# Three row slots and five value slots in the expert gathers of a decoder step, with the steps written out

## Chip, cores and metric

One core of a Trainium2 chip. The time is the device time in microseconds of one execution; lower is better. The kernel before has a median of 2864.75 us over 3 runs (2856.69 to 2865.66).

## What is computed

One inference step of a decoder layer, in float32, for 256 prompt tokens and 32 sample tokens with D = 2048 channels. The first part is a chain of dense products with convolutions and a layer norm. The second part is PEER, a layer of 16384 small experts, and it is the part that the change touches:

```python
q = (ub @ w_q).reshape(PEER_BLOCK, N_PEER_HEADS, 2, D_SUBKEY)
s = jnp.einsum('thpk,hpnk->thpn', q, sub_keys)
v, i = lax.top_k(s, TOPK)                       # 16 best of 128 keys, on two sides
cand = v[:, :, 0, :, None] + v[:, :, 1, None, :]
sc, pos = lax.top_k(cand, TOPK)                 # 16 experts of each token and head
...
act = gelu(einsum('td,tkd->tk', ub, peer_u[eid]))   # a dot with a gathered row of 2048
out = einsum('tk,tkd->td', g * act, peer_v[eid])    # a sum of gathered rows of 2048
```

Each token has 8 heads with 16 experts, and each expert has one row of peer_u and one of peer_v, 8 KB each. They lie in HBM and are fetched by indirect DMAs (gathers).

## The kernel before

The dense products fill the first half of the time: TensorE multiplies weight blocks of 512 columns that SyncE loads, while ScalarE and VectorE split them into a high and a low part. POOL (GpSimd) issues the transfers of the modulation weights there. None of that changes.

The PEER part works in 18 **steps**. A step is one head of a tile of 128 tokens: steps 0 to 7 are the first prompt tile, steps 8 and 9 the sample tile (four heads at once, 32 tokens each), steps 10 to 17 the second prompt tile. For each of its 16 experts per token, one gather of 128 rows x 8 KB (1 MiB) fetches the u rows and one the v rows. In step s:

- **POOL** issues u(s, k) and v(s-1, k) in turn, k from 0 to 15: `gather_u` (L470) and `gather_v` (L477), called by `step`. v runs one step behind u, since its weights are known only when all dots of its step are done. POOL is a queue: a gather that waits holds back all behind it.
- **VectorE** makes a dot of each u row (`step`, L1760), which overwrites the row, and signals `dot_done`. After dot 8 it works out the experts of the next step (`route`: `candidates` and `choose`, L1637 to L1685) and signals `idx_ready`. After dot 15 `weigh` (L1746 to L1749) forms the weights out of gelu and softmax, for which it waits for ScalarE. At the first step of a new tile `take_sum` and at the next one the pieces of `finish` complete the output of the tile before, between the dots.
- **ScalarE** turns each weight into a diagonal matrix (L1190).
- **TensorE** multiplies it with the v row (`add_experts`, L853) and signals `v_done`; the sums of a tile stay in PSUM.

Rows land in two **rings** of slots in SBUF. `uRing` has four slots; u(s, k) goes to slot k % 4 and waits until dot k-4 of the same count is done. `vRing` has four slots; v(s, k) waits until TensorE has used the v row four before it:

```python
at_least_apart(pool, dot_done, TOPK * s + k - 3)
...
at_least_apart(pool, v_done, TOPK * s + k - 3)
```

In step 0 only three u slots are used (`FIRST_RING`, `first_slot`), because the fourth, `uRing[3]`, holds the tokens' vectors u2 of that step. It is free for rows when ScalarE has copied u2 elsewhere (`u2_taken` at 2). Step 0 is made beside the last dense product, with no v rows. After step 17 no u rows are left: the last 16 v rows (`last_row`, L521) use the four v slots and three of the u slots, and VectorE adds half of them (L1853), TensorE the other half (L878).

On POOL the steps from 2 on are a loop with two steps in its body; on TensorE the middle steps of a tile are a loop (L869); on VectorE steps 2 to 7 and 12 to 15 are loops of two steps. There the waits compare with registers, and `at_least_apart` puts an empty instruction behind each. VectorE's time in a dot is the same whichever slot is used.

## Time and profile before

| | |
|---|---|
| median of 3 runs | 2864.75 us (2856.69 to 2865.66) |
| profiled execution | 2863.96 us |
| its span, first to last instruction | 2862.2 us |
| TensorE busy | 2398.7 us (84%), mean granted clock 0.979 |
| VectorE busy | 1741.0 us (61%) |
| ScalarE busy | 655.1 us (23%) |
| POOL busy | 856.9 us (30%) |
| moved by DMA | 910.30 MB, mean 318 GB/s over the span |
| gathers (software queue) | 713.34 MB with the other POOL transfers |

Busy shares are averages over two halves with different limits. "Waits" say for each engine which event ended its idle time; the timeline shows instructions in order with the idle time before them in brackets. A dot whose idle time was ended by a DMA starts when its row has landed, so the starts of dots and of TensorE's v products show when gathers land. The duration of a gather on POOL is the time in which POOL writes its descriptors, not the transfer.

### The profile page before, as it was taken

The page shows a single profiled execution, that of the slowest core. Times are in us where ns is not written, and L with a number is a line of the kernel's source. Part 1 is how long each engine was busy: PE and PEld are TensorE (multiplying, and loading weights), DVE is VectorE, ACT ScalarE, POOL GpSimd, SP SyncE. Part 2 cuts the span into 40 slices and gives each one's busy share as a digit, 9 for nine tenths or more (in the row PEclk, how much of TensorE's full clock was granted, in tenths as well). Part 3 has the DMA queues.
Part 4 walks back from the last instruction along what each step waited for, and adds up shares of the span by engine and source line. Part 5 has one row for each costly group of instructions (what it writes and reads, how often), then busy time and mean ns, then how long its engine had stood idle before and what let it go on. Part 6 is the DMA issues. An engine that isn't in the chain of part 4 may idle for free.

```text
span 2862.2 us, 36942 instructions
## 1 busy us (share of the span) xinstructions
PE 2398.7 (84%) x13736; PEld 1680.2 (59%) x13736; DVE 1741.0 (61%) x3162; ACT 655.1 (23%) x911; POOL 856.9 (30%) x798
## 2 busy tenths in 40 slices
PE   5899999999998999998977777777777777777775
PEld 2599999999998999997833222222222222222222
DVE  2258768768688654546765555555575655555545
ACT  1132333333332453336320111110011101110011
POOL 3311110010110000000363545454343545454442
PEclk9899999999999999998999999999999999999998
DMA  8977785786775545543899999999999999999997
GB/s 276 348 245 270 234 272 189 241 273 196 236 257 182 177 142 168 169 156 100 324 420 422 422 421 422 422 422 422 422 422 421 394 421 422 421 422 421 422 422 287
DMA packets 209533, 910.30 MB, mean 318 GB/s; under 512 B 18629, under 2 KB 18629, under 8 KB 134149
## 3 DMA queue, kind: packets, MB, share of 16 engines
q0 software_dynamic: 111776, 713.34, 61.8%
q1 hardware_dynamic: 97611, 194.98, 21.2%
q8 instruction: 95, 1.56, 0.2%
q14 instruction: 51, 0.42, 0.0%
HBM read 902.09 MB, written 7.86 MB: 318 GB/s over the span
## 4 chain that ended last, share of the span: by engine, by line
PE 51%; DMA 35%; DVE 7%; issue 5%; POOL 2%; ACT 1%; POOLq 0%; DVEq 0%; SPq 0%; ACTq 0%
DMA vRing<-in_peer_v,idxV 23%; PE ps L605 13%; PE ps L609 13%; PE ps L607 12%; DMA uRow<-in_peer_u,idxU 8%; PE ps L853 6%; DMA modRing<-in_w_mod 2%; PE ps L630 2%; DVE uRow L1760 2%; PE ps L580 1%; POOL uRow L470 1%; POOL vRing L477 1%; DVE acc L1392 1%; DMA raw<-in_w_in 1%; PE ps L541 0%
## 5 line engine op out<-in xcount | busy, mean ns | idle before, releaser
L853 PE MATMUL ps<-vRing,diag 128*128 128x512 f32 x2176 | 1007.0, 606 | 354.3 <-DMA vRing<-in_peer_v,idxV 330.5
L853 PEld LDWEIGHTS ps<-vRing,diag 128*128 128x128 f32 x2176 | 394.9, 191 | 961.5 <-issue 846.2
L605 PE MATMUL ps<-actH,wH 128*128 128x288 f32 x2816 | 851.3, 302 | 26.9 <-DVE actL L1291 17.0
L607 PE MATMUL ps<-actL,wH 128*128 128x288 f32 x2816 | 836.3, 297 | 0.0
L609 PE MATMUL ps<-actH,wL 128*128 128x288 f32 x2816 | 833.6, 296 | 0.0
L1319 DVE TENSOR_TENSOR wL<-raw,wH 128x1024 fp32r<-128x1024 f32 x352 | 428.6, 1222 | 356.6 <-ACT wH L900 355.0
L605 PEld LDWEIGHTS ps<-actH,wH 128*128 128x128 f32 x2816 | 533.4, 189 | 57.9 <-issue 43.9
L900 ACT ACTIVATE wH<-raw 128x1024 fp32r<-128x1024 f32 x352 | 372.3, 1060 | 725.8 <-PE ps L609 682.6
L609 PEld LDWEIGHTS ps<-actH,wL 128*128 128x128 f32 x2816 | 535.6, 190 | 0.0
L607 PEld LDWEIGHTS ps<-actL,wH 128*128 128x128 f32 x2816 | 534.5, 190 | 0.1
L477 POOL DMA_INDIRECT vRing<-in_peer_v,idxV x272 | 329.5, 1211 | 480.2 <-PE ps L853 438.9
L1760 DVE SCALAR_TENSOR_TENSOR uRow<-uRow,u2Last 128x2048 f32<-128x2048 f32 x128 | 292.2, 2291 | 237.6 <-DMA uRow<-in_peer_u,idxU 234.2
L470 POOL DMA_INDIRECT uRow<-in_peer_u,idxU x272 | 333.4, 1226 | 216.0 <-DVE uRow L1760 130.8
L1760 DVE SCALAR_TENSOR_TENSOR uRow<-uRow,u2First 128x2048 f32<-128x2048 f32 x112 | 255.6, 2291 | 214.9 <-DMA uRow<-in_peer_u,idxU 211.1
L435 POOL DMA_DIRECT2D restRing<-in_w_mod x128 | 90.9, 712 | 492.1 <-PE ps L630 481.5
L1392 DVE SCALAR_TENSOR_TENSOR acc<-gluP,wAg,acc 128x256 f32<-128x256 f32 x480 | 228.9, 477 | 0.0
L1182 ACT ACT_TABLE_LOAD x18 | 23.1, 1283 | 859.8 <-DVE uRow L1760 859.7
L1392 DVE SCALAR_TENSOR_TENSOR acc<-gluS,wAg,acc 128x32 f32<-128x32 f32 x480 | 117.1, 244 | 0.0
L1760 DVE SCALAR_TENSOR_TENSOR uRow<-uRow,ps 128x2048 f32<-128x2048 f32 x32 | 72.8, 2285 | 50.9 <-DMA uRow<-in_peer_u,idxU 50.0
L458 POOL DMA_DIRECT2D out_new_a_prompt<-outA x1 | 0.5, 526 | 315.3 <-ACT outB L1089 315.3
L1190 ACT ACTIVATE diag<-ident,wts 128x128 f32<-128x128 f32 x288 | 86.1, 387 | 13.3 <-DVE wts L1749 11.8
L580 PE MATMUL ps<-modRing,siluC 128*32 128x512 f32 x256 | 45.1, 787 | 36.0 <-DMA modRing<-in_w_mod 35.9
(229 smaller groups left out, 1136.1 us busy)
## 6 DMA issues: line engine op xcount, KB each, us to landing
raw<-in_w_in SPq DMA_DIRECT2D x224, 512.0 KB, 4.3
restRing<-in_w_mod POOLq DMA_DIRECT2D x128, 512.0 KB, 5.4
modRing<-in_w_mod POOLq DMA_DIRECT2D x64, 512.0 KB, 8.0
raw<-in_w_b_out SPq DMA_DIRECT2D x32, 512.0 KB, 3.7
raw<-in_w_a_out SPq DMA_DIRECT2D x32, 512.0 KB, 3.6
raw<-in_w_o SPq DMA_DIRECT2D x32, 512.0 KB, 3.6
raw<-in_w_q SPq DMA_DIRECT2D x32, 512.0 KB, 4.5
uRow<-in_peer_u,idxU POOLq DMA_INDIRECT x288, 16.4
```

The costliest lines, as they stand in the source:

```text
L435: pool.dma_start(restRing[:, v % MRING], w_mod_v[:, k:k + 2, col:col + 512])\
L470: pool.indirect_dma_start(uRing[k % 4][:, :], None, peer_u, bass.IndirectOffsetOnAxis(ap=idxU[:, par_, k:k + 1], axis=0))\
L477: pool.indirect_dma_start(vRing[:, k % 4, :], None, peer_v, bass.IndirectOffsetOnAxis(ap=idxV[:, par_, k:k + 1], axis=0))\
L605: nc.tensor.matmul(out, wh, actH[:, kc, :], start=(kc == 0), stop=False, skip_group_check=True)
L607: nc.tensor.matmul(out, wh, actL[:, kc, :], start=False, stop=False, skip_group_check=True)
L609: mm = nc.tensor.matmul(out, wl, actH[:, kc, :], start=False, stop=(kc == NCH - 1), skip_group_check=True)
L853: mm = nc.tensor.matmul(ps[:, 4 + n, :], diag[:, k, :], vRing[:, k % 4, n * 512:(n + 1) * 512], start=(first and k == 0), stop=True, skip_ ...
L900: nc.scalar.activation(wH[:, u % RING], raw[:, u % RING], ACT.Copy).then_inc(hi_ready, 1)
L1190: nc.scalar.activation(diag[:, k, :], ident[:, :], ACT.Copy, scale=wts[:, par_, k:k + 1]).then_inc(diag_ready, 1)
L1319: V.tensor_tensor(wL[:, u % RING], raw[:, u % RING], wH[:, u % RING].bitcast(F32), ALU.subtract).then_inc(lo_ready, 1)
L1392: chain.link(V.scalar_tensor_tensor(out=out, in0=src, scalar=w, in1=out, op0=ALU.mult, op1=ALU.add))
L1760: V.scalar_tensor_tensor(out=row, in0=row, scalar=1.0, in1=u2_of(t), op0=ALU.mult, op1=ALU.mult, accum_out=dots[:, par_, k:k + 1]).then_in ...
```

## The change

There are three u slots (`uRing[0]` to `uRing[2]`) and five v slots (the four of `vRing` and `uRing[3]`) in all steps. Slots and semaphore counts follow from a running number n = 16 s + k, in `u_place` and `v_place`. u(s, k) now waits for dot n-3, v(s, k) for the v row n-5. v(0, 4), the first in the shared slot, waits for all dots of step 0. The last 16 v rows use five v slots and two u slots. The loops of the steps on POOL, TensorE and VectorE are written out, with constant waits.

The order of POOL's queue stays the same, u and v in turn. uRow_115 to uRow_118 are the four slots of `uRing`, idxU and idxV the experts' numbers. Before, in the first half of step 1:

```order
L470 DMA uRow_118<-in_peer_u,idxU 128x2048 [waits dot_done,u2_taken]
L477 DMA vRing<-in_peer_v,idxV 128x2048
L470 DMA uRow_115<-in_peer_u,idxU 128x2048 [waits dot_done]
L477 DMA vRing<-in_peer_v,idxV 128x2048 [waits v_done]
L470 DMA uRow_116<-in_peer_u,idxU 128x2048 [waits dot_done]
L477 DMA vRing<-in_peer_v,idxV 128x2048 [waits v_done]
L470 DMA uRow_117<-in_peer_u,idxU 128x2048 [waits dot_done]
```

The same place (k from 3) in the changed kernel:

```order
L479 DMA uRow_116<-in_peer_u,idxU 128x2048 [waits dot_done]
L487 DMA vRing<-in_peer_v,idxV 128x2048
L479 DMA uRow_117<-in_peer_u,idxU 128x2048 [waits dot_done]
L487 DMA uRow_118<-in_peer_v,idxV 128x2048 [waits dot_done]
L479 DMA uRow_115<-in_peer_u,idxU 128x2048 [waits dot_done]
L487 DMA vRing<-in_peer_v,idxV 128x2048 [waits v_done]
L479 DMA uRow_116<-in_peer_u,idxU 128x2048 [waits dot_done]
```

uRow_118 has become a slot for values, and a u row returns to its slot after three u rows.

POOL's tail, the last 16 v rows. Before:

```order
L521 DMA vRing<-in_peer_v,idxV 128x2048 [waits v_done,idxv_ready]
L521 DMA vRing<-in_peer_v,idxV 128x2048 [waits v_done] x3
L521 DMA uRow_116<-in_peer_v,idxV 128x2048 [waits dot_done]
L521 DMA uRow_117<-in_peer_v,idxV 128x2048 [waits dot_done]
L521 DMA uRow_118<-in_peer_v,idxV 128x2048 [waits dot_done]
```

In the changed kernel:

```order
L517 DMA vRing<-in_peer_v,idxV 128x2048 [waits v_done,idxv_ready]
L517 DMA vRing<-in_peer_v,idxV 128x2048 [waits v_done]
L517 DMA uRow_118<-in_peer_v,idxV 128x2048 [waits v_done]
L517 DMA vRing<-in_peer_v,idxV 128x2048 [waits v_done] x2
L517 DMA uRow_116<-in_peer_v,idxV 128x2048 [waits dot_done]
L517 DMA uRow_117<-in_peer_v,idxV 128x2048 [waits dot_done]
```

The first five wait for TensorE instead of the first four, and the two behind them for VectorE instead of three.

The diff:

```diff
--- before.py
+++ after.py
@@ -289,7 +289,7 @@
         idx_ready = sem("idx_ready")
         idxv_ready = sem("idxv_ready")
         u_in = [sem(f"u_in{k}") for k in range(4)]
-        v_in = [sem(f"v_in{k}") for k in range(4)]
+        v_in = [sem(f"v_in{k}") for k in range(5)]
         dot_done = sem("dot_done")
         act_done = sem("act_done")
         wts_ready = sem("wts_ready")
@@ -319,21 +319,29 @@
         def group(c, lo=0, hi=N):
             return ps[:, bass.ds(bank_set(c), 4), lo:hi]
 
-        FIRST_RING = 3
-        OVER = [1, 1, 2, -4]
-
-        def first_slot(k):
-
-            return (k + 2) % FIRST_RING
-
-        LAST_RING = 7
+        U_RING, V_RING, LAST_RING = 3, 5, 7
+
+        def u_place(s, k):
+
+            n = TOPK * s + k
+            return uRing[n % U_RING][:, :], u_in[n % U_RING], 16 * (n // U_RING + 1)
+
+        def v_slot(n):
+            return vRing[:, n, :] if n < 4 else uRing[3][:, :]
+
+        def v_place(s, k):
+
+            n = TOPK * s + k
+            return v_slot(n % V_RING), v_in[n % V_RING], 16 * (n // V_RING + 1)
 
         def last_row(k):
 
             n = k % LAST_RING
-            if n < 4:
-                return vRing[:, n, :], v_in[n], 16 * (4 * (STEPS - 1) + k // LAST_RING + 1)
-            return uRing[n - 3][:, :], u_in[n - 3], 16 * (4 * STEPS + OVER[n - 3] + k // LAST_RING + 1)
+            if n < V_RING:
+                slot, landed, count = v_place(STEPS - 1, n)
+                return slot, landed, count + 16 * (k // LAST_RING)
+            m = n - V_RING + 1
+            return uRing[m][:, :], u_in[m], 16 * ((TOPK * STEPS - m + U_RING - 1) // U_RING + k // LAST_RING + 1)
 
         def raw_count(c, u):
 
@@ -464,56 +472,44 @@
             pool.wait_ge(new_out, 16 * (3 + DEC_B))
             nc.gpsimd.iota(iota[:, :], pattern=[[1, NCAND]], base=0, channel_multiplier=0).then_inc(const_ready, 1)
 
-            def gather_u(s, par_, k):
-
-                at_least_apart(pool, dot_done, TOPK * s + k - 3)
-                pool.indirect_dma_start(uRing[k % 4][:, :], None, peer_u,
-                                        bass.IndirectOffsetOnAxis(ap=idxU[:, par_, k:k + 1], axis=0))\
-                    .then_inc(u_in[k % 4], 16)
-
-            def gather_v(s, par_, k):
-
-                at_least_apart(pool, v_done, TOPK * s + k - 3)
-                pool.indirect_dma_start(vRing[:, k % 4, :], None, peer_v,
-                                        bass.IndirectOffsetOnAxis(ap=idxV[:, par_, k:k + 1], axis=0))\
-                    .then_inc(v_in[k % 4], 16)
-
-            def step(s, par_, second=False):
-
-                at_least_apart(pool, idx_ready, s + 1)
-                for k in range(TOPK):
-                    if second and k < FIRST_RING:
-                        pool.wait_ge(dot_done, TOPK + k - 2)
-                    if second and k == FIRST_RING:
-                        pool.wait_ge(u2_taken, 2)
-                    gather_u(s, par_, k)
-                    if k == 0:
-                        if second:
-                            pool.wait_ge(scores_out, 1 + len(SCORE_ROUNDS))
-                        at_least_apart(pool, idxv_ready, s)
-                    gather_v(s - 1, 1 - par_, k)
-
+            def gather_u(s, k):
+
+                at_least(pool, dot_done, TOPK * s + k - U_RING + 1)
+                slot, landed, _ = u_place(s, k)
+                pool.indirect_dma_start(slot, None, peer_u,
+                                        bass.IndirectOffsetOnAxis(ap=idxU[:, s % 2, k:k + 1], axis=0))\
+                    .then_inc(landed, 16)
+
+            def gather_v(s, k):
+
+                at_least(pool, v_done, TOPK * s + k - V_RING + 1)
+                slot, landed, _ = v_place(s, k)
+                pool.indirect_dma_start(slot, None, peer_v,
+                                        bass.IndirectOffsetOnAxis(ap=idxV[:, s % 2, k:k + 1], axis=0))\
+                    .then_inc(landed, 16)
 
             pool.wait_ge(side_out, 3)
             pool.wait_ge(act_lo, 16)
-            pool.wait_ge(idx_ready, 1)
-            for k in range(TOPK):
-                at_least(pool, dot_done, k - FIRST_RING + 1)
-                pool.indirect_dma_start(uRing[first_slot(k)][:, :], None, peer_u,
-                                        bass.IndirectOffsetOnAxis(ap=idxU[:, 0, k:k + 1], axis=0))\
-                    .then_inc(u_in[first_slot(k)], 16)
-
-            step(1, 1, second=True)
-            with pool.Fori(1, STEPS // 2) as i:
-                step(2 * i, 0)
-                step(2 * i + 1, 1)
+            for s in range(STEPS):
+                pool.wait_ge(idx_ready, s + 1)
+                for k in range(TOPK):
+                    gather_u(s, k)
+                    if k == 0 and s > 0:
+                        if s == 1:
+                            pool.wait_ge(u2_taken, 2)
+                            pool.wait_ge(scores_out, 1 + len(SCORE_ROUNDS))
+                        pool.wait_ge(idxv_ready, s)
+                    if s > 0:
+                        if s == 1 and k == V_RING - 1:
+                            pool.wait_ge(dot_done, TOPK)
+                        gather_v(s - 1, k)
             pool.wait_ge(idxv_ready, STEPS)
             for k in range(TOPK):
                 slot, landed, n = last_row(k)
-                if k < 4:
-                    pool.wait_ge(v_done, TOPK * (STEPS - 1) + k - 3)
+                if k < V_RING:
+                    pool.wait_ge(v_done, TOPK * (STEPS - 1) + k - V_RING + 1)
                 elif k < LAST_RING:
-                    pool.wait_ge(dot_done, TOPK * (STEPS - 1) + 10 + k)
+                    pool.wait_ge(dot_done, TOPK * STEPS)
                 elif (k - LAST_RING) % 2 == 1:
                     pool.wait_ge(v_done, TOPK * (STEPS - 1) + (k - LAST_RING) // 2 + 1)
                 else:
@@ -848,9 +844,10 @@
                     if beside and k == 14:
                         turn_samples()
                     pe.wait_ge(diag_ready, TOPK * s + k + 1)
-                    pe.wait_ge(v_in[k % 4], 16 * (4 * s + k // 4 + 1))
+                    slot, landed, count = v_place(s, k)
+                    pe.wait_ge(landed, count)
                     for n in range(4):
-                        mm = nc.tensor.matmul(ps[:, 4 + n, :], diag[:, k, :], vRing[:, k % 4, n * 512:(n + 1) * 512],
+                        mm = nc.tensor.matmul(ps[:, 4 + n, :], diag[:, k, :], slot[:, n * 512:(n + 1) * 512],
                                               start=(first and k == 0), stop=True, skip_group_check=True)
                     mm.then_inc(v_done, 1)
 
@@ -866,7 +863,7 @@
                 at_least(pe, f_free, t)
                 add_experts(a, True, beside=(t == 0))
                 if b - a > 1:
-                    with pe.Fori(a + 1, b) as s:
+                    for s in range(a + 1, b):
                         add_experts(s, False)
                 if t < 2:
                     add_experts(b, False)
@@ -1714,8 +1711,8 @@
             def first_dot(k):
                 if k == 0:
                     dve.wait_ge(u2_taken, 1)
-                dve.wait_ge(u_in[first_slot(k)], 16 * (k // FIRST_RING + 1))
-                row = uRing[first_slot(k)][:, :]
+                row, landed, count = u_place(0, k)
+                dve.wait_ge(landed, count)
                 V.scalar_tensor_tensor(out=row, in0=row, scalar=1.0, in1=uRing[3][:, :], op0=ALU.mult, op1=ALU.mult,
                                        accum_out=dots[:, 0, k:k + 1]).then_inc(dot_done, 1)
 
@@ -1755,8 +1752,8 @@
                 chain.restart()
                 for k in range(TOPK):
 
-                    at_least_apart(dve, u_in[k % 4], 16 * (4 * s + k // 4 + 1 + OVER[k % 4]))
-                    row = uRing[k % 4][:, :]
+                    row, landed, count = u_place(s, k)
+                    dve.wait_ge(landed, count)
                     V.scalar_tensor_tensor(out=row, in0=row, scalar=1.0, in1=u2_of(t),
                                            op0=ALU.mult, op1=ALU.mult,
                                            accum_out=dots[:, par_, k:k + 1]).then_inc(dot_done, 1)
@@ -1832,11 +1829,11 @@
                 step(t, a + 1, 1, pieces=finish(t - 1) if t > 0 else ())
                 chain.restart()
                 if t == 0:
-                    with dve.Fori(0, (b - a - 1) // 2) as i:
+                    for i in range((b - a - 1) // 2):
                         step(t, a + 2 + 2 * i, 0)
                         step(t, a + 3 + 2 * i, 1)
                 if t == 2:
-                    with dve.Fori(0, (b - a - 3) // 2) as i:
+                    for i in range((b - a - 3) // 2):
                         step(t, a + 2 + 2 * i, 0)
                         step(t, a + 3 + 2 * i, 1)
                     step(t, b - 1, 0)
```

## Rows read from the trace of the kernel before

**Rows 1.** The page: what moved in 40 equal slices, and the instruction queues

```profile
GB/s 276 348 245 270 234 272 189 241 273 196 236 257 182 177 142 168 169 156 100 324 420 422 422 421 422 422 422 422 422 422 421 394 421 422 421 422 421 422 422 287
...
q8 instruction: 95, 1.56, 0.2%
...
q14 instruction: 51, 0.42, 0.0%
```

**Rows 2.** Windows: busy per engine; last three: PE clock, DMA share, GB/s

```profile
1720.00:1740.00 20.00, 14.80 (x33) 5.75 (x32) 17.75 (x52) 0.00 (x0) 7.89 (x6) 1.00 1.01 421
...
2080.00:2100.00 20.00, 14.71 (x32) 5.75 (x32) 19.72 (x20) 5.24 (x12) 10.40 (x9) 1.00 1.01 421
```

**Rows 3.** Waits: who waited for whom, us in total, times, longest

```profile
DVE uRow L1760 <- DMA uRow<-in_peer_u,idxU: 495.3, 196, 4.5
...
POOL vRing L477 <- PE ps L853: 438.9, 180, 7.1
...
POOL uRow L470 <- DVE uRow L1760: 130.8, 25, 10.0
```

**Rows 4.** VectorE's timeline, steps 4, 5: start, duration, [idle before <- its end]

```profile
1719.99 2.29 DVE L1760 SCALAR_TENSOR_TENSOR uRow<-uRow,u2First 128x2048 f32<-128x2048 f32 x1 [2.68 <-DMA uRow<-in_peer_u,idxU]
...
1731.42 2.28 DVE L1760 SCALAR_TENSOR_TENSOR uRow<-uRow,u2First 128x2048 f32<-128x2048 f32 x1
...
1733.63 2.29 DVE L1760 SCALAR_TENSOR_TENSOR uRow<-uRow,u2First 128x2048 f32<-128x2048 f32 x1
...
1739.90 2.29 DVE L1760 SCALAR_TENSOR_TENSOR uRow<-uRow,u2First 128x2048 f32<-128x2048 f32 x1 [1.77 <-DMA uRow<-in_peer_u,idxU]
...
1761.60 2.29 DVE L1760 SCALAR_TENSOR_TENSOR uRow<-uRow,u2First 128x2048 f32<-128x2048 f32 x1 [0.45 <-DVE ex L1747]
...
1764.79 2.29 DVE L1760 SCALAR_TENSOR_TENSOR uRow<-uRow,u2First 128x2048 f32<-128x2048 f32 x1 [0.81 <-DMA uRow<-in_peer_u,idxU]
```

**Rows 5.** POOL in order of time, the same route

```profile
1723.40 0.94 POOL L470 DMA_INDIRECT uRow<-in_peer_u,idxU  x1 [0.30 <-issue]
...
1726.91 0.94 POOL L477 DMA_INDIRECT vRing<-in_peer_v,idxV  x1 [2.57 <-PE ps L853]
...
1734.48 2.24 POOL L470 DMA_INDIRECT uRow<-in_peer_u,idxU  x1 [6.63 <-DVE uRow L1760]
```

**Rows 6.** POOL, then VectorE, in step 0: gathers with an empty queue

```profile
1406.97 1.68 POOL L502 DMA_INDIRECT uRow<-in_peer_u,idxU  x1 [8.02 <-DVE uRow L1719]
...
1410.32 2.75 POOL L502 DMA_INDIRECT uRow<-in_peer_u,idxU  x1 [1.67 <-DVE uRow L1719]
...
1413.18 2.29 DVE L1719 SCALAR_TENSOR_TENSOR uRow<-uRow,uRow 128x2048 f32<-128x2048 f32 x1 [0.92 <-DMA uRow<-in_peer_u,idxU]
...
1417.79 2.29 DVE L1719 SCALAR_TENSOR_TENSOR uRow<-uRow,uRow 128x2048 f32<-128x2048 f32 x1 [2.31 <-DMA uRow<-in_peer_u,idxU]
...
1420.94 2.29 DVE L1719 SCALAR_TENSOR_TENSOR uRow<-uRow,uRow 128x2048 f32<-128x2048 f32 x1 [0.85 <-DMA uRow<-in_peer_u,idxU]
```

**Rows 7.** VectorE and POOL at the first change of tile

```profile
2072.86 2.29 DVE L1760 SCALAR_TENSOR_TENSOR uRow<-uRow,ps 128x2048 f32<-128x2048 f32 x1 [2.67 <-DMA uRow<-in_peer_u,idxU]
...
2084.77 2.33 POOL L470 DMA_INDIRECT uRow<-in_peer_u,idxU  x1 [3.92 <-DVE uRow L1760]
```

**Rows 8.** TensorE and POOL at the second change of tile

```profile
2238.77 3.67 PE L853 MATMUL ps<-vRing,diag 128*128 128x512 f32 x8 [1.30 <-DMA vRing<-in_peer_v,idxV]
...
2254.14 2.31 POOL L470 DMA_INDIRECT uRow<-in_peer_u,idxU  x1 [9.98 <-DVE uRow L1760]
...
2270.27 3.67 PE L853 MATMUL ps<-vRing,diag 128*128 128x512 f32 x8 [1.68 <-DMA vRing<-in_peer_v,idxV]
```

**Rows 9.** POOL, TensorE and VectorE in the tail

```profile
2803.94 1.85 POOL L521 DMA_INDIRECT vRing<-in_peer_v,idxV  x1 [3.44 <-PE ps L853]
...
2810.50 3.67 PE L878 MATMUL ps<-vRing,diag 128*128 128x512 f32 x8 [1.88 <-DMA vRing<-in_peer_v,idxV]
...
2813.65 2.35 DVE L1853 SCALAR_TENSOR_TENSOR uRow<-uRow,wts,uRow 128x2048 f32<-128x2048 f32 x1 [3.98 <-DMA uRow<-in_peer_v,idxV]
```

## The prediction

> **What bounds the kernel now.** I read the page's 40 slices first, then windows, then the waits, then the instructions of one step in order of time. The slices show two halves [rows 1]: from the twentieth slice on (about 1430 us) the transfers run at 420 to 424 GB/s, with one slice at 394, until the last slice. In that half 16 u rows and 16 v rows of 1 MiB are gathered in each step. A window with a route (1720 to 1740) and one with the first change of tile (2080 to 2100) both show a DMA share of 1.01 and 421 GB/s [rows 2]. So the stream of gathers sets the end; an engine matters only if it makes the stream run dry. The waits agree: VectorE (495.3 us) and TensorE (330.5 us) wait for transfers, and POOL, which issues the gathers, waits mostly for TensorE to free a v slot (438.9 us, 180 times) and rarely for VectorE to free a u slot (130.8 us, 25 times, at most 10.0) [rows 3]. Each of those 25 is a place where the u ring is the limit, and the change makes this ring shorter.
>
> **How a stall of VectorE looks.** Rows [4, 5] are one step. A dot that waits for DMA starts when its row lands: dots 8 and 12 start at 1719.99 and 1739.90, so eight gathers land in 19.91 us, 2.49 us each. After dot 8 VectorE chooses the next step's experts (the route) and starts dot 9 only at 1731.42; it ends as dot 10 starts, at 1733.63. POOL issues u12 at 1723.40 and v12 at 1726.91, then waits 6.63 us for dot 9, because u13 goes into the slot of u9. It takes 2.24 us instead of the usual 0.94: it ends at 1736.72, some 0.8 us after dot 10, which runs meanwhile (1733.63 + 2.29 = 1735.92).
>
> How late may a gather be issued? Where nothing is queued in front of it, the time from the end of its POOL instruction to the use of the row is 1413.18 - 1408.65 = 4.53, 1417.79 - 1413.07 = 4.72 [rows 6] and 2810.50 - 2805.79 = 4.71 us [rows 9]. I take 4.65. Then u13, issued by 1736.72, could be there at 1741.37; its turn in the stream is 1739.90 + 4.98 = 1744.88. So four slots have 3.5 us to spare in each route. That is why no gap shows.
>
> **The change, part by part.**
>
> (1) Three u slots. Now u12 is the gather that waits for dot 9, and all behind it in POOL's queue, v12 too, waits with it. It is issued when u13 was, by 1736.72, so it lands at 1741.37; its turn is 1739.90. The stream stops for **1.47 us**. The fifth v slot doesn't help: POOL takes u and v strictly in turn. After a stop the next gathers also come late: in the trace the second one is 3.15 us behind the first instead of 2.49, twice (1420.94 - 1417.79 and 2813.65 - 2810.50) [rows 6, 9]: 0.66 us. At the second change of tile the stream is interrupted just once and twelve gathers take 2270.27 - 2238.77 = 31.50 us instead of 29.87 [rows 8]: 1.6 us. I take 0.9 us, nearer to the two single cases. So 2.4 us a route; bounds 1.32 (4.5 us of latency, no after-effect) and 3.1 (4.72 and 1.6). Steps 1 to 16 have a route each: **16 x 2.4 = 38.4 us** (21 to 50).
>
> A rule speaks against the first part of this. In the row a gather that overlaps a dot lasts until 0.8 us after the dot's end. By the Trainium skill, "SBUF — State Buffer", section "Who interferes with whom", copies, casts and tensor_scalar can lock GpSimd out, while a tensor_tensor with two inputs was not seen to stall a DMA. Read onto these dots it would let u12 be issued at once; that is the second rival below.
>
> (2) The turn of a step. There dot 0 starts late, at 1761.60 [rows 4], for the weights. With three slots u3 of that step waits for it: free at 1763.9 (a dot lasts 2.29 us), issued at the latest behind dot 1, which starts at 1764.79, so by 1767.9 (2.29 and 0.8 us later), landing at 1772.6. Its turn is seven u rows after u12, 1739.90 + 7 x 4.98 = 1774.7. Covered with 2.1 us to spare. If that cover is smaller than I think, each step pays again (third rival).
>
> (3) The changes of tile. At the first, VectorE has the tile's sum to take before dot 0 of step 9; the gather held by it ended at 2084.77 + 2.33 = 2087.10, which gives 2091.8. Its turn with three slots is eight gathers after the row of the dot at 2072.86, 2092.8 [rows 7]: nothing, by 1.0 us. At the second change POOL waits 9.98 us for dot 0 of step 11 and issues u4 at 2254.14 [rows 8], until 2256.45; it lands at 2261.1. Its turn is nine gathers behind the v row that TensorE begins at 2238.77: 2261.2, so it is just in time. With three slots this is u3, whose turn is 4.98 us earlier: **+5.0 us**.
>
> (4) Steady state. u(n) is issued when dot n-3 is done, not when TensorE frees a v slot. Both gathers (0.94 us each) fit into VectorE's pause between dots (4.98 less 2.29), and a row lands some 11 us after its issue (three u rows, 14.9, less the dot and the issue). That is above 4.65 by far: nothing.
>
> (5) The start. u3 of step 1 waits for dot 0 of that step, and v0 also for ScalarE's copy of u2 (u2_taken). The first has about the slack of (2); in the trace that copy has ended before POOL comes to v0. Nothing. v4's wait for the last dot of step 0 is long over.
>
> (6) The tail. Today v3 of the last step waits for TensorE, is issued at 2803.94 and lands 0.6 us late, the one behind it 0.7 us later still [rows 9]. With five v slots v3 waits for one v row less (five microseconds earlier); v4 is the one issued at 2803.94, by 2805.8, and lands in time. The dots that v5 and v6 wait for are over by then. **-1.4 us**.
>
> (7) Loops written out. TensorE gets ten more bodies of 64 matmuls, POOL about 400 rows, VectorE about 280. Waits on constants replace waits on registers; both lie beside the stream. Fetching the code does not: the page counts 95 + 51 instruction packets for 2 MB [rows 1]. An estimate from these: some 2000 instructions of 64 bytes or more, 0.15 MB, are 0.4 us at 422 GB/s if spread evenly; but a packet of 16 KB on one of 16 engines (26 GB/s) can hold a gather up by 0.6 us, so ten to twelve could cost 7. I take **+2 us**.
>
> Sum: 38.4 + 5.0 - 1.4 + 2 = +44 us. The profiled execution took 2863.96 us (its span 2862.2, 1.8 us around it), 0.8 below the median of 2864.75, so it stands for the runs. **Forecast 2908 us.** About 0.3% (8.6 us) is what a measurement of this kernel can tell from no change.
>
> **Rivals.**
>
> *Faster or not slower: nothing runs dry and the stream's own losses go.* The Trainium skill, "Runtime: NRT & Kernel Launch", section "Instruction fetch mechanics", says that taken branches force fetches and that kernels do better written out. As a mechanism here: loop turns and register waits delay issues; without them and with five v slots, the 1.6 us of the second change of tile and the 1.4 us of the tail go. What else the stream lost: 207 gathers from dot 8 at 1719.99 to 2238.77 took 4.0 us more than 2.487 each, of which 2.5 is the 1 MiB output of tile 0, and 216 from 2270.27 to 2810.50 took 3.0 more, 0.6 of it in the tail [rows 4, 8, 9]: 3.9 us. In all 6.9: 2857 us. It decides only if a late gather needs less than 3.2 us (4.65 - 1.47) from its issue to its landing. No row shows less than 4.5. Chance 3%.
>
> *No difference: POOL isn't held by dot 10.* Then u12 is issued at 1734.48 + 0.94 = 1735.42 and lands at 1740.07, 0.17 us late: 16 x 0.2 = 3 us, the second change of tile costs 3.5 (2254.14 + 0.94 + 4.65 = 2259.7 against 2256.2), plus 2, less 1.4: 2871 us. Against it: a gather beside a dot took 2.24 and 2.31 us [rows 5, 8]. Chance 7%.
>
> *Much slower: the stream stops twice a step.* If the turn of a step also starves it (slack 2.1 us, worked out from one step) or if the thinner queue loses 1% of its rate in the 1400 us, 15 to 25 us come on top: 2923 to 2935 us. The slack is positive in the rows. Chance 12%.
>
> The forecast itself, one stop a route: 78%. Its bounds: 21 + 5.0 - 1.4 + 0.4 = +25 (2889) and 50 + 6 - 1.4 + 7 = +62 (2926). The range that leaves out 2 in 10 is 2884 to 2929: below it lie the first two rivals, above it half of the last. Slower by over 0.3%: 90%; within 0.3%: 7%; faster: 3%.
>
> **What would show it.** In the changed profile a step lasts about 82 us instead of 79.6 (32 gathers of 2.49); POOL's wait for VectorE before u rows is by far the longest of its waits, the one for TensorE is near nothing; in the route the gather held back is u12, it lasts over 2 us, and dot 12 starts about 21.4 us after dot 8 instead of 19.9; the windows of the routes fall to about 0.97 of DMA share or some 400 GB/s and the others stay at 422. TensorE's and VectorE's busy times don't change. I am wrong if dot 12 stays at 19.9 us after dot 8 (then latency or POOL's hold was misread), if windows without a route lose rate (then the queue is too thin), or if a second gap stands at the turn of the step.

## The result and the profile after

The changed kernel takes **2906.29 us** (median of 4 runs, 2900.21 to 2911.55), the kernel before 2865.2 us (4 runs, 2856.69 to 2867.6): a ratio of **1.0148**, with a 95% interval of 1.0119 to 1.0177. The forecast was 2908 us. The profiled execution took 2907.31 us, with a span of 2905.4 us, which is 43.2 us more than before.

The page of the changed kernel, the lines that answer to [rows 1], with the busy times of its first part ahead:

```profile
PE 2424.9 (83%) x13736; PEld 1692.3 (58%) x13736; DVE 1740.9 (60%) x3162; ACT 655.2 (23%) x911; POOL 825.3 (28%) x798
...
GB/s 277 340 256 269 233 268 205 231 265 178 258 233 202 166 146 166 166 112 199 345 406 405 406 415 412 404 405 406 414 415 404 369 405 408 403 405 408 407 422 302
...
q8 instruction: 106, 1.74, 0.2%
...
q14 instruction: 57, 0.47, 0.0%
```

Where [rows 1] had 420 to 422 in all slices from the 21st to the last but one, with one of 394, there is now 403 to 415, with one of 369; a slice of 73 us holds most of a step of 82. Only the next to last slice, in the last step, which has no route, still reads 422. VectorE's busy time is that of before (1741.0 there), so no work was added; the time between the work grew. TensorE's is not that of before: 2424.9 against 2398.7 us for the same 13736 instructions.

Windows of 20 us over one and a half steps (busy time and count per engine; the last three columns are TensorE's granted clock, the DMA share and GB/s; the windows without a line here read 1.01 or 1.02):

```profile
1720.00:1740.00 20.00, 14.80 (x34) 5.84 (x33) 15.09 (x48) 0.00 (x0) 5.01 (x6) 1.00 1.01 422
1740.00:1760.00 20.00, 14.67 (x30) 5.92 (x29) 10.18 (x11) 0.00 (x0) 14.06 (x10) 0.91 0.90 359
1760.00:1780.00 20.00, 14.97 (x34) 5.76 (x32) 9.73 (x13) 7.96 (x21) 9.43 (x8) 1.00 1.01 422
...
1820.00:1840.00 20.00, 12.79 (x23) 5.07 (x23) 11.85 (x12) 0.00 (x0) 12.38 (x8) 0.85 0.91 357
```

Of these windows only those behind a route lose rate; the others run at 421 to 423 GB/s. A loss spread over all windows would have meant a queue that is too thin; this is one gap. The waits say for whom:

```profile
POOL uRow L479 <- DVE uRow L1757: 657.5, 195, 14.3
DVE uRow L1757 <- DMA uRow<-in_peer_u,idxU: 545.1, 202, 5.0
```

POOL waited for VectorE 25 times in [rows 3] and now 195 times. Its 180 waits for TensorE before a v row are gone: the view has line 487 only with "issue" and one wait of 1.4 us for ScalarE in step 1. That long total proves nothing by itself, since most of the 195 are covered. The route shows which one is not. VectorE's timeline (start, duration, idle before and what ended it) has of step 4 the dots 8, 9, 10, 12, 13 and 14:

```profile
1726.73 2.29 DVE L1757 SCALAR_TENSOR_TENSOR uRow<-uRow,u2First 128x2048 f32<-128x2048 f32 x1 [2.66 <-DMA uRow<-in_peer_u,idxU]
...
1738.16 2.28 DVE L1757 SCALAR_TENSOR_TENSOR uRow<-uRow,u2First 128x2048 f32<-128x2048 f32 x1
...
1740.37 2.28 DVE L1757 SCALAR_TENSOR_TENSOR uRow<-uRow,u2First 128x2048 f32<-128x2048 f32 x1
...
1748.20 2.29 DVE L1757 SCALAR_TENSOR_TENSOR uRow<-uRow,u2First 128x2048 f32<-128x2048 f32 x1 [3.33 <-DMA uRow<-in_peer_u,idxU]
...
1754.32 2.29 DVE L1757 SCALAR_TENSOR_TENSOR uRow<-uRow,u2First 128x2048 f32<-128x2048 f32 x1 [3.82 <-DMA uRow<-in_peer_u,idxU]
...
1759.29 2.29 DVE L1757 SCALAR_TENSOR_TENSOR uRow<-uRow,u2First 128x2048 f32<-128x2048 f32 x1 [2.67 <-DMA uRow<-in_peer_u,idxU]
```

And POOL in the same route: u11, u12, v12, u13.

```profile
1729.30 0.94 POOL L479 DMA_INDIRECT uRow<-in_peer_u,idxU  x1 [2.78 <-DVE uRow L1757]
...
1740.72 2.74 POOL L479 DMA_INDIRECT uRow<-in_peer_u,idxU  x1 [9.24 <-DVE uRow L1757]
1743.77 1.92 POOL L487 DMA_INDIRECT vRing<-in_peer_v,idxV  x1 [0.30 <-issue]
1745.99 0.94 POOL L479 DMA_INDIRECT uRow<-in_peer_u,idxU  x1 [0.30 <-issue]
```

Dot 12 starts 1748.20 - 1726.73 = 21.47 us after dot 8 (19.91 in [rows 4], 21.4 forecast), because u12 was issued only once dot 9 was done and, beside dots 10 and 11, took 2.74 us to write: it ends at 1743.46 and is used 4.74 us later. Dot 13 comes another 6.12 us on, where 4.97 is the stream's own pace: 1.56 + 1.15 = 2.7 us for this route.

The whole difference, worked out from the landings of all 576 gathers as the trace has them (excess over 2.486 us each, so that a saturated stream has none; a step counts from its first landing to the first of the next step):

| stretch | before | after | difference | forecast |
|---|---|---|---|---|
| first landing of step 1, and step 1 outside its route | 1434.64, +3.7 | 1429.90, +7.9 | -0.5 | 0 |
| 16 routes, from u12 to six gathers on | 0.7 | 38.6 | **+37.9** | +38.4 |
| second change of tile (step 11 outside its route) | 2.5 | 9.3 | **+6.8** | +5.0 |
| tail | 1.4 | 0 | -1.5 | -1.4 |
| all other steps together | | | +0.5 | +2 (code) |
| last gather landed | 2841.07 | 2884.29 | **+43.2** | +44 |

At the second change of tile, after, TensorE's timeline:

```profile
2267.57 5.24 PE L859 MATMUL ps<-fin,fold 128*32 128x512 f32 x8 [2.55 <-DVE fin L1775]
2275.18 10.57 PE L850 MATMUL ps<-vRing,diag 128*128 128x512 f32 x24 [2.37 <-DVE fin L1777]
```

and POOL's, where u3 now waits:

```profile
2277.83 2.81 POOL L479 DMA_INDIRECT uRow<-in_peer_u,idxU  x1 [14.33 <-DVE uRow L1757]
```

The wait of 9.98 us in [rows 8] has become 14.33.

### The profile page after: what moved, and what is told of

It reads as the page before. It is cut to its first block, busy times and chain, and to the rows that moved or that the text cites. A ratio compares the mean times of both kernels' runs of the same rounds, so it can differ in the third digit from the quotient of the medians.

```text
span 2905.4 us, 35509 instructions
## 1 busy us (share of the span) xinstructions
PE 2424.9 (83%) x13736; PEld 1692.3 (58%) x13736; DVE 1740.9 (60%) x3162; ACT 655.2 (23%) x911; POOL 825.3 (28%) x798
## 4 chain that ended last, share of the span: by engine, by line
PE 44%; DMA 31%; DVE 15%; POOL 6%; issue 3%; ACT 1%; DVEq 0%; POOLq 0%; SPq 0%; ACTq 0%
DMA uRow<-in_peer_u,idxU 27%; PE ps L601 13%; PE ps L605 12%; PE ps L603 12%; DVE uRow L1757 7%; POOL uRow L479 4%; PE ps L626 2%; DMA modRing<-in_w_mod 2%; DMA vRing<-in_peer_v,idxV 2%; POOL vRing L487 2%; PE ps L576 1%; DVE acc L1389 1%; DVE onehot L1674 1%; DVE onehot L1677 1%; DVE eidF L1680 1%
## 5 line engine op out<-in xcount | busy, mean ns | idle before, releaser
L850 PE MATMUL ps<-vRing,diag 128*128 128x512 f32 x1744 | 828.9, 621 | 306.3 <-DMA vRing<-in_peer_v,idxV 287.4
L850 PEld LDWEIGHTS ps<-vRing,diag 128*128 128x128 f32 x1744 | 326.4, 197 | 805.4 <-issue 777.7
L479 POOL DMA_INDIRECT uRow<-in_peer_u,idxU x288 | 346.1, 1202 | 808.6 <-DVE uRow L1757 657.5
L487 POOL DMA_INDIRECT vRing<-in_peer_v,idxV x218 | 252.4, 1158 | 71.1 <-issue 69.7
L850 PE MATMUL ps<-uRow,diag 128*128 128x512 f32 x432 | 202.5, 613 | 67.9 <-DMA uRow<-in_peer_v,idxV 65.3
L850 PEld LDWEIGHTS ps<-uRow,diag 128*128 128x128 f32 x432 | 79.7, 194 | 188.3 <-issue 181.8
```

The source lines that it names most:

```text
L479: pool.indirect_dma_start(slot, None, peer_u, bass.IndirectOffsetOnAxis(ap=idxU[:, s % 2, k:k + 1], axis=0))\
L487: pool.indirect_dma_start(slot, None, peer_v, bass.IndirectOffsetOnAxis(ap=idxV[:, s % 2, k:k + 1], axis=0))\
L850: mm = nc.tensor.matmul(ps[:, 4 + n, :], diag[:, k, :], slot[:, n * 512:(n + 1) * 512], start=(first and k == 0), stop=True, skip_group_ch ...
```

## The experiments

Each was timed beside the kernel before on the same chip; e1 to e4 were measured together, so were e5 to e8, and e9 to e11.

| run | made from | median us | before us | ratio (95%) |
|---|---|---|---|---|
| e1 loops written out | before | 2863.11 | 2860.02 | 1.0006 (0.9991 to 1.0021) |
| e2 three and four slots | after | 2912.13 | 2860.02 | 1.0190 (1.0163 to 1.0216) |
| e3 values first | after | 2910.7 | 2860.02 | 1.0182 (1.0156 to 1.0208) |
| e4 pause after dot 9 | after | 2909.65 | 2860.02 | 1.0176 (1.0150 to 1.0202) |
| e5 route split | after | 2867.91 | 2861.61 | 1.0023 (1.0013 to 1.0034) |
| e6 route +1.9 us | before | 2862.39 | 2861.61 | 1.0003 (0.9988 to 1.0017) |
| e7 route +5.2 us | before | 2910.52 | 2861.61 | 1.0165 (1.0134 to 1.0195) |
| e8 one value ahead | after | 2872.53 | 2861.61 | 1.0037 (1.0023 to 1.0051) |
| e9 two values ahead | after | 2891.54 | 2858.9 | 1.0118 (1.0096 to 1.0140) |
| e10 two short pauses | after | 2885.4 | 2858.9 | 1.0108 (1.0083 to 1.0133) |
| e11 split and ahead | after | 2871.13 | 2858.9 | 1.0042 (1.0028 to 1.0056) |

**e1: the loops alone.** The kernel before, rings 4 and 4, with only the loops over the steps written out.

```diff
-            with pool.Fori(1, STEPS // 2) as i:
+            for i in range(1, STEPS // 2):
...
-                    with pe.Fori(a + 1, b) as s:
+                    for s in range(a + 1, b):
...
-                    with dve.Fori(0, (b - a - 1) // 2) as i:
+                    for i in range((b - a - 1) // 2):
```

> The kernel before with only its step loops on POOL, TensorE and VectorE written out; the rings stay at four and four slots. Theory (the time is lost where three u slots run dry in each route): no route loses anything, so 2863 to 2868 us, and dot 12 starts 19.9 us after dot 8. Rival (written-out code costs, by its fetches through the full transfer engines or by stalls at new code): a good part of the 41 us shows here, 2880 us or more. Third reading (loop turns cost today): below 2860 us.

1.0006: no difference. Its instruction queues moved 106 and 57 packets, as those of the changed kernel do, against 95 and 51 [rows 1]. So the written-out code costs nothing that can be measured, nor does it gain, and the 41 us belong to the rings.

**e2: three and four.** The changed kernel without its fifth v slot.

```diff
-        U_RING, V_RING, LAST_RING = 3, 5, 7
+        U_RING, V_RING, LAST_RING = 3, 4, 7
...
```

The counts of the tail and the wait for the last dot of step 0 are adapted to it.

> The changed kernel with four value slots instead of five; the last slot lies idle except for u2 and the tail. Theory (POOL takes u and v in turn, so the fifth value slot can't help while the u ring blocks): within 3 us of the changed kernel, 2904 to 2911 us, the tail giving up its 1.5 us. Rival (five value slots do save something in each step, so three u slots alone are worse): 2915 us or more.

The loss stays: 1.0190 against 1.0148 for three and five, with intervals that overlap a little, and the profiled spans are alike (2904.6 and 2905.4 us). In the routes its landings lose 38.2 us, those of three and five 38.6. So the fifth v slot does nothing for the routes. It shows in the tail, where the landings of three and four lose 2.8 us and those of three and five none. The median of 2912.13 us lies 1 us above the range of the theory and below that of the rival; whether the fifth slot is worth up to 0.4% in all these two separate comparisons don't settle.

**e3: values first.** From step 2 on v(k) is issued ahead of u(k).

```diff
+                    if s > 1:
+                        if k == 0:
+                            pool.wait_ge(idxv_ready, s)
+                        gather_v(s - 1, k)
+                        gather_u(s, k)
+                        continue
```

> The changed kernel, but from step 2 on POOL issues the value gather of each pair ahead of the u gather. While the u gather waits for dot 9, one more MiB (2.49 us) is then queued. Theory: the gap of 1.3 to 1.8 us per route is covered with some 1 us to spare, dot 12 starts 19.9 us after dot 8 in all steps but step 1; the second change of tile still loses 2.5 us and its after-effect: 2866 to 2872 us. Rival (three u slots make the queue too thin, or landing after a long stall of VectorE is late for another reason than the order): 2890 us or more.

A miss, and an error of counting. Turning every pair round moves u8 as well as u12, so u12 is still eight gathers behind u8 and its turn comes no later. In its timeline dot 8 starts at 1722.68 and dot 12 at 1743.80: 21.12 us. What matters is how many gathers lie between the row that VectorE last took on time and the one that waits; only a gather moved across u12 alone changes that (e8).

**e4: a pause after dot 9.** Seven MAX8 whose results are unused, so that POOL can write u12 beside no dot.

```diff
+            def pause(n):
+                for r in range(n):
+                    chain.link(V.max(top[:, 0, 0:8], sc0[:, 0, :]))
+                    chain.all()
+                chain.all()
...
+                    if more and k == TOPK // 2 + 1:
+                        pause(7)
```

> The changed kernel, but VectorE makes seven small MAX8 instructions (about 2 us, one operand, results unused) between dots 9 and 10 of a step with a route. Theory (the held gather is blocked by dot 10, which reads two operands from SBUF): POOL writes the descriptors of u12 in 0.94 us instead of 2.74, about 1.8 us earlier, so the first gap of 1.3 to 1.8 us goes to about 0 and its after-effect mostly too: 2870 to 2878 us although VectorE does more. Rival (POOL isn't held by VectorE; the long duration is something else, as a cold descriptor path after a long wait): the gather still takes over 2 us and the time stays at 2906 us or grows.

POOL's timeline, u12, v12, u13:

```profile
1739.84 0.94 POOL L479 DMA_INDIRECT uRow<-in_peer_u,idxU  x1 [9.23 <-DVE uRow L1763]
1741.09 0.94 POOL L487 DMA_INDIRECT vRing<-in_peer_v,idxV  x1 [0.30 <-issue]
1744.42 2.75 POOL L479 DMA_INDIRECT uRow<-in_peer_u,idxU  x1 [2.39 <-DVE uRow L1763]
```

The mechanism is confirmed and the price isn't: 2909.65 us against 2870 to 2878. u12 takes 0.94 us instead of 2.74, and its first gap is gone from all routes but those of steps 1 and 9. But the pause makes dot 10 late by 2.3 us, so u13 is issued late and now is the one held. The gap has moved one row down: the routes lose 31.7 us instead of 38.6, and the rest comes behind them. The expectation had left out the next row in the queue.

**e10: two short pauses.** So the pause was halved and put after dot 9 and after dot 10: four MAX8 each, results unused.

```diff
+                    if more and k in (TOPK // 2 + 1, TOPK // 2 + 2):
+                        pause(4)
```

> The changed kernel with four small MAX8 instructions (1.3 us) between dots 9 and 10 and again between dots 10 and 11, instead of seven (2.3 us) after dot 9 alone. The long pause brought u12 in on its turn, but made dot 10 late, which then held u13. Theory: now both u12 and u13 are written in 0.94 us, u13 is released 3.6 us after dot 9 and lands 1.6 us ahead of its turn, so the gap and most of what follows go: 2870 to 2885 us. Rival (being held by a dot isn't what makes the gather late, or gathers that start after a stall lose 2 us in any case): 2900 us or more.

The same gathers, and v13 behind them:

```profile
1730.83 0.94 POOL L479 DMA_INDIRECT uRow<-in_peer_u,idxU  x1 [9.23 <-DVE uRow L1763]
1732.08 2.88 POOL L487 DMA_INDIRECT vRing<-in_peer_v,idxV  x1 [0.30 <-issue]
1735.26 0.94 POOL L479 DMA_INDIRECT uRow<-in_peer_u,idxU  x1 [0.30 <-issue]
1736.51 2.02 POOL L487 DMA_INDIRECT vRing<-in_peer_v,idxV  x1 [0.30 <-issue]
```

Both u rows are written in 0.94 us, and the dots now hold the v rows between them. 1.0108; the median of 2885.4 us is just above the range. The routes lose 16.3 us, 1.0 each instead of 2.4. This kernel gives VectorE 2.6 us more to do in each step and isn't slower for it: 1.0108 against 1.0148 of the changed kernel, each beside its own runs of before, with intervals that still overlap between 1.0119 and 1.0133; of the profiled spans it has the shorter by 22 us (2883.2 against 2905.4). The hold by dots is a part of the cause, beside the wait.

**e5: the route split.** Half of the route (scores and candidates) after dot 8, the choice after dot 10. Nothing is added or left out.

```diff
-                        route(s + 1, 1 - par_)
+                        take_scores(s + 1)
+                        candidates()
+                    if more and k == TOPK // 2 + 2:
+                        choose(1 - par_)
```

> The changed kernel with the route of VectorE in two parts: the scores and candidates (4.3 us) after dot 8, the choice (4.9 us) after dot 10. VectorE does the same work, no pause between two dots is longer than 5 us. Theory (it is the length of the pause against the u slots): a released u gather is then at least 4 us ahead of its turn, no gap in any route, 2864 to 2872 us (the second change of tile keeps its extra 6 us, the tail saves 1.5). Rival (three u slots lose in the whole step, by a thin queue): 2890 us or more.

VectorE's timeline, dots 8, 9, 10 and 12:

```profile
1715.80 2.29 DVE L1757 SCALAR_TENSOR_TENSOR uRow<-uRow,u2First 128x2048 f32<-128x2048 f32 x1 [2.67 <-DMA uRow<-in_peer_u,idxU]
...
1722.29 2.29 DVE L1757 SCALAR_TENSOR_TENSOR uRow<-uRow,u2First 128x2048 f32<-128x2048 f32 x1
...
1725.74 2.29 DVE L1757 SCALAR_TENSOR_TENSOR uRow<-uRow,u2First 128x2048 f32<-128x2048 f32 x1 [1.15 <-DMA uRow<-in_peer_u,idxU]
...
1736.08 2.29 DVE L1757 SCALAR_TENSOR_TENSOR uRow<-uRow,u2First 128x2048 f32<-128x2048 f32 x1 [0.89 <-DMA uRow<-in_peer_u,idxU]
```

No dot but those behind a half of the route is late: dot 9 starts 6.5 us after dot 8, not 11.4, dot 10 again waits for its row, and POOL issues u12 at 1724.86, in 0.94 us. Dot 12 comes 20.28 us after dot 8; at 0.37 us over 19.91 this is one of the small interruptions that the kernel before has too, and the landings behind u12 lose nothing in any of the 16 routes. **1.0023, in the range expected**: with three and five slots and the same work, 35 of the 41 us are gone once VectorE isn't away from its dots for 9 us at a stretch. That is the strongest test of the cause, since it changes neither the rings nor the order of the gathers. What is left stands mostly at the second change of tile, which keeps 8.2 us outside its route (2.5 before; more on both numbers below, at (3)).

**e6 and e7: the other way round.** The kernel before, four and four slots, with a longer route (6 and 16 MAX8, results unused, measured at 1.9 and 5.2 us). The forecast rests on 3.5 us to spare with four slots; if that is so, 1.9 costs nothing and 5.2 does.

```diff
                         route(s + 1, 1 - par_)
+                        pause(6)
```

In e7 the number is 16.

> The kernel before, four and four slots, with six small MAX8 instructions (1.9 us, results unused) added at the end of each route. Theory (four slots have 3.5 us to spare in a route): no change, 2860 to 2868 us, dot 12 still 19.9 us after dot 8. Rival (the pause of VectorE is paid with four slots too, only less): 16 x 1.9 = 31 us more, 2890 us or more.

> The same with sixteen MAX8 instructions (5.2 us). Theory: the released gather is now 1.7 us late, with an after-effect of about 1 us, in 14 steps (in steps 8 and 9 the dots read one operand from PSUM and do not hold the gather back): 14 x 2.7 = 38 us, 2897 to 2906 us, about what the changed kernel takes. Rival (all of the pause is paid): 16 x 5.2 = 83 us, 2945 us; rival (POOL or the transfers have more in hand than the 3.5 us): 2862 us.

1.0003 and 1.0165. In e7 VectorE's pause, then dots 12, 13 and 14:

```profile
1738.41 5.22 DVE L1755 MAX8 top<-sc 128x8 f32<-128x128 f32 x16
...
1750.41 2.29 DVE L1766 SCALAR_TENSOR_TENSOR uRow<-uRow,u2First 128x2048 f32<-128x2048 f32 x1
...
1753.97 2.29 DVE L1766 SCALAR_TENSOR_TENSOR uRow<-uRow,u2First 128x2048 f32<-128x2048 f32 x1 [1.26 <-DMA uRow<-in_peer_u,idxU]
...
1760.25 2.29 DVE L1766 SCALAR_TENSOR_TENSOR uRow<-uRow,u2First 128x2048 f32<-128x2048 f32 x1 [3.98 <-DMA uRow<-in_peer_u,idxU]
```

Dot 8 of that step starts at 1726.98, so u13's turn is 1726.98 + 24.88 = 1751.86; it is used at 1753.97, a gap of 2.1 us. The slack gives 5.2 - 3.5 = 1.7 us. The margin of the kernel before is thus shown from both sides: 1.9 us more cost nothing, and of 5.2 us 2.1 came through, which puts it at about 3.1 in this step. Its four u slots have the same failure as three, only later. The price came out above the range, since the next row follows 6.28 us behind instead of 4.97: the routes lose 54.0 us together, 3.4 each.

**e8: one value ahead.** In steps 1 to 16 v12 is issued ahead of u12.

```diff
+                early = {12: (12,)} if 0 < s < STEPS - 1 else {}
                 for k in range(TOPK):
+                    for e in early.get(k, ()):
+                        gather_v(s - 1, e)
                     gather_u(s, k)
...
-                        gather_v(s - 1, k)
+                        if not any(k in e for e in early.values()):
+                            gather_v(s - 1, k)
```

> The changed kernel, but in steps 1 to 16 POOL issues v12 ahead of u12, so that it stands in the queue while u12 waits for dot 9; all other pairs keep their order. Putting v ahead of u in every pair left the turn of u12 where it was, eight gathers behind u8; this one moves it to nine, 2.49 us later. Theory: the first gap (1.3 to 1.8 us) goes, and with it what follows it: 2866 to 2874 us. Rival (what is lost in a route hangs on the start of gathers after a pause of POOL, whatever stands in the queue): 2895 us or more.

POOL's timeline, v12, u12, u13:

```profile
1726.35 0.94 POOL L487 DMA_INDIRECT vRing<-in_peer_v,idxV  x1 [0.30 <-issue]
1735.28 2.75 POOL L479 DMA_INDIRECT uRow<-in_peer_u,idxU  x1 [7.99 <-DVE uRow L1761]
1738.33 1.91 POOL L479 DMA_INDIRECT uRow<-in_peer_u,idxU  x1 [0.30 <-issue]
```

VectorE's timeline, dots 12 and 13 (dot 8 starts at 1721.28):

```profile
1743.80 2.29 DVE L1761 SCALAR_TENSOR_TENSOR uRow<-uRow,u2First 128x2048 f32<-128x2048 f32 x1 [4.37 <-DMA uRow<-in_peer_u,idxU]
1746.53 2.29 DVE L1761 SCALAR_TENSOR_TENSOR uRow<-uRow,u2First 128x2048 f32<-128x2048 f32 x1 [0.43 <-DMA uRow<-in_peer_u,idxU]
```

Dot 12 now comes 22.52 us after dot 8, which is nine gathers (22.4) and no gap. u12 is as late as ever and held as long (2.75 us); it has one gather more in front of it to be late behind. **1.0037, as expected**; the 16 routes lose 4.6 us together. Whether it takes the fifth v slot was not tried: with four, v12 would wait for the v row k = 8, as v13 does in e9, where it is issued at 1727.79 after a wait of 0.55 us, long before u12 (1735.23).

**e9: two values ahead.** v12 and v13 ahead of u12, and v3, v4 ahead of u3 where a tile changes.

```diff
-                early = {12: (12,)} if 0 < s < STEPS - 1 else {}
+                early = ({12: (12, 13)} if 0 < s < STEPS - 1 else {}) | ({3: (3, 4)} if s in (TILES[1][0] + 1, TILES[2][0] + 1) else {3: (3,)} if s == 1 else {})
```

(the line removed is that of e8)

> The changed kernel with v12 and v13 ahead of u12 in steps 1 to 16, v3 and v4 ahead of u3 in steps 9 and 11 (the changes of tile), and v3 ahead of u3 in step 1. Theory: with one value ahead some 0.3 us per route was left, with two none; the second change of tile loses 5 us less than in the changed kernel, the start 2 us less: 2858 to 2866 us, level with the kernel before or up to 3 us below it. Rival (the loss there is not one of queued rows): 2870 us or more.

1.0118, a miss (2891.54 us against 2858 to 2866). POOL's timeline, u12 to u15:

```profile
1735.23 2.75 POOL L479 DMA_INDIRECT uRow<-in_peer_u,idxU  x1 [6.51 <-DVE uRow L1761]
1738.29 1.91 POOL L479 DMA_INDIRECT uRow<-in_peer_u,idxU  x1 [0.30 <-issue]
1740.50 0.94 POOL L479 DMA_INDIRECT uRow<-in_peer_u,idxU  x1 [0.30 <-issue]
1741.74 0.94 POOL L487 DMA_INDIRECT vRing<-in_peer_v,idxV  x1 [0.30 <-issue]
1748.68 3.02 POOL L479 DMA_INDIRECT uRow<-in_peer_u,idxU  x1 [6.00 <-DVE uRow L1761]
```

With two v rows taken out from between them, u12, u13 and u14 follow one another, and u15 must wait for dot 12, which waits for a row that is only just landing. u15 ends at 1751.70, is used at 1756.67 (4.97 us later), and the stream has stopped for it. Three u rows in a row used up all three u slots, and the fourth stopped POOL.

**e11: split and ahead.** e5 with v3 and v4 ahead of u3 in steps 9 and 11 and v3 ahead of u3 in step 1, meant to regain the change of tile.

```diff
+                early = ({3: (3, 4)} if s in (TILES[1][0] + 1, TILES[2][0] + 1) else {3: (3,)} if s == 1 else {})
```

> The changed kernel with the route in two parts, as before, and v3 and v4 ahead of u3 in steps 9 and 11, v3 ahead of u3 in step 1. Theory: the split alone left 5 us at the second change of tile and a few at the start; with them gone 2857 to 2864 us, at most 3 us below the kernel before. Rival (the change of tile is lost to VectorE's work itself): 2868 us as with the split alone.

1.0042, a miss: not under before, and no better than the split alone (1.0023). At the second change of tile POOL issues

```profile
2255.90 2.83 POOL L479 DMA_INDIRECT uRow<-in_peer_u,idxU  x1 [11.50 <-DVE uRow L1761]
2260.50 0.95 POOL L479 DMA_INDIRECT uRow<-in_peer_u,idxU  x1 [1.78 <-DVE uRow L1761]
2265.21 3.09 POOL L479 DMA_INDIRECT uRow<-in_peer_u,idxU  x1 [3.76 <-DVE uRow L1761]
```

u3, u4, u5, each behind a dot of its own. The step loses 9.3 us outside its route: as in e9, the gap moved, here for the most part from u3 to u5 (1.6 and 4.6 us of the landings). A part may be TensorE's fold, which took 5.14 us here and 3.62 in e5 (see (3) below). No kernel here is faster than the one before; the nearest with three u slots is e5.

## Why the prediction was right

By its own steps:

- **(1) The routes, +38.4.** Measured +37.9. In 14 of the 16 the first gap is 1.25 to 1.82 us, mean 1.50 (forecast 1.47), and what follows brings the loss to 2.1 to 3.6, mean 2.65 (forecast 2.4). In steps 8 and 9 it is only 0.4 and 1.2: the sum is near because a slightly small price met two cheap routes. That it is VectorE's absence in the route is shown by e5 (absence broken up, loss gone), that the wait is on u12's place in the queue by e8, that the hold beside dots has a part in it by e4 and e10. The aftermath, 0.9 forecast, was 1.15 in the mean; why it comes at all and varies from 0.6 to 1.9 us was not found.
- **(2) The turn of a step, 0.** Outside routes and step 1, the first step and the second change of tile apart, all steps together lose 0.5 us more than before. The third rival, a second stop in each step, didn't come: the windows at the turn of a step read 422 GB/s.
- **(3) The changes of tile, 0 and +5.0.** The first: 0.4 us more than before (3.7 and 3.3 us outside the route), which is among the 0.5. The second measured +6.8. The sum had taken dot 0's start as fixed, and the dot that frees u3 is behind TensorE's fold for the tile's sum. In the profiled execution of the changed kernel this took 5.24 us instead of 3.62 (row above; before at 2244.99), 1.6 us more. In 2268 to 2274 TensorE was granted 0.76 of its full clock, a mean of both levels (1.2 and 2.4 GHz), and 1.00 at the same place before (the two windows below); in the 10 us ahead, at 1.00, it had been busy for 6.7. But the long fold isn't the rings' doing. In TensorE's timeline it is as long in e1, with the rings of before, and short in e2, with three u slots:

```profile
2238.53 5.19 PE L862 MATMUL ps<-fin,fold 128*32 128x512 f32 x8 [2.55 <-DVE fin L1778]
```

```profile
2265.55 3.62 PE L858 MATMUL ps<-fin,fold 128*32 128x512 f32 x8 [2.55 <-DVE fin L1774]
```

  By the landings the gap at u3 is 4.9 us in e2 and e5, whose folds are short, and 6.7 and 6.8 in the changed kernel and in e8, whose folds are long; 5.0 was forecast. With four slots the step loses 2.5 us outside its route with the short fold (before) and 4.7 to 5.5 with the long one (e1, e6, e7). So +6.8 sets a long fold against a short one. Like against like, three slots cost 5.0 and 5.7 us (e2 and e5 against before) or 3.8 to 4.7 (the changed kernel and e8 against e1, e6 and e7): the term was sized about right. Why the clock is low at the fold in some profiled executions and not in others stays open.
- **(4) Steady state, 0.** As forecast: nearly all of the 195 waits of POOL are covered.
- **(5) The start, 0.** Measured -0.5, but that is luck: both waits that were set at nothing cost something. v0 waited 1.43 us for ScalarE's copy, which the sum took to be over, and v0 and u1 landed 3.9 and 3.7 us behind the row in front of them (2.5 before). And u3 waited 5.62 us for dot 0, took 2.82 us to write and landed 2.3 us late. In all step 1 lost 4.2 us more than before; its first landing had come 4.7 us earlier. Where the 4.7 come from stays open; in the profiled executions of e1, e5 and e8, this landing lay at 1427.5, 1426.1 and 1431.2, so much of it may be chance.
- **(6) The tail, -1.4.** Measured -1.5.
- **(7) The code, +2.** e1 says +3.1 us in the medians with an interval from -2.6 to +6.0, and the landings of the changed kernel leave 0.5. Nothing that can be measured. The fetches rose by 17 packets and 0.23 MB, where ten to twelve and 0.15 MB were estimated.

The rivals: that of no difference (POOL not held by dot 10) falls with u12's row of 2.74 us, in e8 as in the changed kernel. One of the two rows held against it was misread, without effect on the sum: the gather of 2.31 us in [rows 8] was held by the sum of a tile, not by a dot (last section). The one that wins by written-out loops falls with e1: the rule of the Trainium skill, "Runtime: NRT & Kernel Launch", section "Instruction fetch mechanics", has no effect here that e1 could measure; the fetches are 163 packets in the whole run.

Two of the signs that were named were wrong. The windows of the routes were to fall to about 400 GB/s; in fact the 20 us that begin with the route (1720) read 422, and those behind it (1740) take the whole gap and read 359; 400 is near what a slice of the page shows, where the gap is spread over 73 us. And TensorE's busy time did change, by 26.2 us, with its clock (last section).

Windows after, columns as above, of the fold at the second change of tile:

```profile
2268.00:2274.00 6.00, 4.81 (x8) 0.86 (x6) 1.16 (x1) 1.65 (x3) 0.00 (x0) 0.76 0.97 404
```

and before, where the fold ran from 2244.99:

```profile
2240.00:2250.00 10.00, 6.07 (x14) 1.56 (x12) 4.11 (x5) 6.50 (x20) 1.47 (x2) 1.00 1.01 420
```

## What to carry to other kernels

A slot is worth most in the ring whose consumer stops longest at a stretch, not in the one whose waits add up to most: 438.9 us of waits on the v ring were covered and cost nothing, while the 25 waits on the u ring, 130.8 us in all, marked the place where the stream had only some 3 us to spare. Before moving a slot, take the consumer's longest absence and add the latency of the producer's issue; if that is more than the rows in flight last, shorten the absence (e5) or let another row go ahead (e8). And when a gap is closed, look at the next row of the same ring, which in e4, e9 and e11 took it over.
